# Moving the compression branch into the first projection, spreading modulation tiles, and merging combination with the second normalisation

**Trace summary.** How to read it: one execution, slowest core, us unless ns; L and a number is a source line. 1 busy time by engine, 2 the same in 40 slices (tenths; PEclk the granted TensorE clock), 3 DMA queues, 4 the chain that set the end, 5 groups by cost and what they waited for, 6 DMA issues and landing times. The chain is left out here.

```text
span 3838.6 us, 39707 instructions
## 1 busy us (share of the span) xinstructions
PE 3383.1 (88%) x13912; PEld 2336.3 (61%) x13912; DVE 2909.8 (76%) x4717; ACT 1386.3 (36%) x1678; POOL 720.4 (19%) x720
## 2 busy tenths in 40 slices
PE   7979969999999999993889999878888888888876
PEld 4757757777777777772768687644344443443432
DVE  4566668999999999995788254378888888888885
ACT  2223436777777777772213343111111111111110
POOL 0000001000000000001000010034444444444442
PEclk9957989999999999996899989989999999999999
DMA  5343038999999999994323302299999999999997
GB/s 198 99 168 115 10 126 307 381 367 374 373 366 378 370 369 378 366 371 162 98 77 110 99 1 99 80 377 417 421 415 407 421 413 414 411 420 416 406 421 326
DMA packets 253621, 1106.23 MB, mean 288 GB/s; under 512 B 21233, under 2 KB 30577, under 8 KB 187601
## 3 DMA queue, kind: packets, MB, share of 16 engines
q1 hardware_dynamic: 166130, 521.50, 37.5%
q0 software_dynamic: 80640, 562.07, 35.7%
q10 hardware_dynamic: 6720, 20.97, 1.4%
HBM read 1071.44 MB, written 33.03 MB: 288 GB/s over the span
## 5 line engine op out<-in xcount | busy, mean ns | idle before, releaser
L2298 PE MATMUL peer_acc<-peer_rows,peer_diag 128*128 128x512 f32 x2048 | 983.7, 629 | 218.0 <-DVE peer_diag L2450 217.2
L1634 DVE TENSOR_TENSOR moe_w_lo<-ring,moe_w_hi 128x2048 fp32r<-128x2048 f32 x384 | 861.7, 2286 | 49.4 <-ACT moe_w_hi L1550 49.4
L2298 PEld LDWEIGHTS peer_acc<-peer_rows,peer_diag 128*128 128x128 f32 x2048 | 390.9, 200 | 747.1 <-issue 413.9
L2233 POOL DMA_INDIRECT peer_rows<-in_peer_uv,peer_ids x512 | 578.6, 1130 | 930.4 <-PE peer_acc L2298 682.2
L1550 ACT ACTIVATE moe_w_hi<-ring 128x2048 fp32r<-128x2048 f32 x384 | 713.8, 1913 | 106.4 <-DMA ring<-in_exp_w 68.3
L2445 DVE CUSTOM_DVE_ANT_0 peer_rows<-peer_rows,peer_h 128x1024 f32<-128x1024 f32 x512 | 618.8, 1223 | 158.4 <-DMA peer_rows<-in_peer_uv,peer_ids 149.5
L2357 ACT ACTIVATE peer_gelu<-peer_dot 128x2 f32<-128x2 f32 x256 | 52.0, 203 | 1130.6 <-DVE peer_dot L2445 1130.5
L1413 POOL COPY moe_col<-slots 128x1 uint32 (+1 forms) x32 | 53.0, 1658 | 1068.9 <-PE moe_tp L1442 973.1
L2450 DVE TENSOR_SCALAR peer_diag<-consts_sb,peer_gelu,peer_gates 128x128 f32<-128x128 f32 x512 | 161.5, 389 | 68.3 <-ACT peer_gelu L2357 67.1
L241 DVE TENSOR_TENSOR mix_lo<-ring,mix_hi 128x2048 fp32r<-128x2048 f32 (+1 forms) x56 | 125.6, 2257 | 76.1 <-ACT mix_hi L232 75.4
L1459 PE MATMUL moe_yp<-moe_w_hi,moe_hidt_hi 128*128 128x512 f32 x512 | 168.2, 409 | 2.1 <-DVE moe_hidt_lo L1629 2.1
(11 more groups left out here) (447 smaller groups left out, 5822.5 us busy)
## 6 DMA issues: line engine op xcount, KB each, us to landing
ring<-in_exp_w SPq DMA_DIRECT2D x384, 1024.0 KB, 7.1
ring<-in_w_in SPq DMA_DIRECT2D x38, 1024.0 KB, 5.2
ring<-in_ada_w SPq DMA_DIRECT2D x16, 1024.0 KB, 7.6
y_rows<-moe_y ACTq DMA_DIRECT2D x32, 512.0 KB, 6.9
ring<-in_ada_w SPq DMA_DIRECT2D x4, 2048.0 KB, 17.9
ring<-in_w_out SPq DMA_DIRECT2D x8, 1024.0 KB, 5.0
ring<-in_peer_wq SPq DMA_DIRECT2D x4, 2048.0 KB, 18.5
peer_rows<-in_peer_uv,peer_ids POOLq DMA_INDIRECT x512, 12.6
```

Of the source, the lines that this page charges most:

```text
L1634: nc.vector.tensor_tensor(w_lo[:, slot, :], env.ring[:, slot, :], w_hi[:, slot, :].bitcast(F32), ALU.subtract).then_inc(lo_done, 1)
L2233: nc.gpsimd.indirect_dma_start(rows[:, n % SL, :], None, d["peer_uv"], bass.IndirectOffsetOnAxis(ids[:, u % 4, s:s + 1], 0)).then_inc(gath ...
L2298: last = nc.tensor.matmul(acc[:, t % 2, q, :], diag[:, n % SL], rows[:, n % SL, D + q * W:D + (q + 1) * W], start=first, stop=final)
```

**Timings so far.**

- median of 3 executions: 3841.49 us
- the profiled execution's own time: 3840.8 us
- its span: 3838.6 us
- mean granted TensorE clock: 0.934
- TensorE matmul busy: 3383.1 us (88%)
- TensorE weight load busy: 2336.3 us (61%)
- VectorE busy: 2909.8 us (76%)
- ScalarE busy: 1386.3 us (36%)
- GpSimd busy: 720.4 us (19%)

**Reference program.**

```python
cond = jax.nn.silu(c)
mod = (cond @ ada_w[l] + ada_b[l])[:, None, :]
sh1, sc1, g1, sh2, sc2, g2 = jnp.split(mod, 6, axis=-1)
h = rms_norm(x, ln1_g[l]) * (1.0 + sc1) + sh1
x = x + g1 * hybrid_mixer(h, w_in[l], w_out[l], ...)   # projection, compressed + selected + window attention
h = rms_norm(x, ln2_g[l]) * (1.0 + sc2) + sh2
x = x + g2 * sparse_moe(h, ...)                        # 4 of 32 experts for each row
# second block
h = rmsnorm(x, norm1_g)
z = h @ w_in                                           # convolution branch, forgetting attention, gates
```

**Modification.** The compression branch moves into the projection's stage: its transposes, position products, hidden layer, output and key transposes stand between half tiles of the projection on TensorE. The tiles are taken in the order 1, 0, 2, 3, 4, 5, since tile 1 holds the branch's inputs. Four modulation tiles are summed in this stage, from loads into unused parts of `z`, and four in attention, one operation in two of three steps. The final sums over partitions of all eight are in the output stage. Rounding and splitting of the output weights is cut into quarters. `combine` and `norm_split` become one stage that works by tiles of 128 rows; two of the four splits of the first weights move into the convolution's stage. The gates' sigmoid is the last instruction of ScalarE in the projection's stage.

```diff
+ORDER = (1, 0, 2, 3, 4, 5)
+def project_and_compress(env, mod, c_act, ht, z, kct, vc, gs, pieces):
...
+            for i in range(4):
+                half_load(i)
+            pieces.load_tile(sp, d["w_in"], ORDER[2] * W, cols[ORDER[2]])
+            for i in range(4, 8):
+                half_load(i)
             for c in range(2):
+                sp.dma_start(w1[:, c], d["cmp_w1"][c].rearrange("(a r) m -> r a m", r=P)).then_inc(w1_landed, 16)
+            for q in range(3, len(cols)):
+                pieces.load_tile(sp, d["w_in"], ORDER[q] * W, cols[ORDER[q]])
 
         @block.tensor
         def _(pe):
+            def turn_rows(n):
+                pe.wait_ge(doubled, n + 1)
+                if n >= 2:
+                    pe.wait_ge(low_moved, n - 1)
+                    pe.wait_ge(high_moved, n - 1)
                 for t in range(NT):
+                    last = nc.tensor.transpose(turned[:, n % 2, t * P:(t + 1) * P], twice[:, n, t].rearrange("p r e -> p (r e)"), env.const("ident"))
                 last.then_inc(turn, 1)
...
+            tiles.multiply(pe, ht)
+            tiles.multiply(pe, ht, freed, 0)
+            turn_rows(0)
+            turn_rows(1)
+            tiles.half(pe, ht, 0, freed, NT)
+            turn_rows(2)
+            turn_rows(3)
+            tiles.half(pe, ht, 1)
+            tiles.half(pe, ht, 0, freed, 2 * NT)
+            position()
+            hide(0)
+            tiles.half(pe, ht, 1)
+            hide(1)
+            tiles.half(pe, ht, 0, freed, 3 * NT)
+            widen()
+            tiles.half(pe, ht, 1)
+            tiles.half(pe, ht, 0, freed, 4 * NT)
+            turn_keys()
+            tiles.half(pe, ht, 1)
...
         @block.vector
...
+            for i in range(3):
+                sum_half(i)
+            for q, j in enumerate(ORDER):
+                if q == 1:
+                    dve.wait_ge(freed, NT)
+                    for n in range(2 * GROUPS):
+                        c0 = (C_KC, C_VC)[n // GROUPS] + n % GROUPS * HD
+                        nc.vector.tensor_copy(twice[:, n], z[:, :, c0:c0 + HD].unsqueeze(2).to_broadcast([P, NT, 2, HD])).then_inc(doubled, 1)
+                    for i in range(5, 8):
+                        sum_half(i)
+                if q == 2:
+                    for n in range(2 * GROUPS):
+                        keep_high(n)
+                if q == 3:
+                    dve.wait_ge(poss, 1)
+                    nc.vector.tensor_copy(bias[:], pps).then_inc(bias_ok, 1)
+                if q == 4:
+                    keys()
+                    scale_keys()
...
+                if of_tile(j):
+                    dve.wait_ge(freed, NT * (q + 1))
+                    square_sums(j)
+                if q + 2 < len(cols):
+                    for m in range(2):
+                        pieces.split(dve)
+                scale_heads(j)
+                if q == 0:
+                    for i in range(3, 5):
+                        sum_half(i)
...
     def act_between(act, g):
-        if g in (33, 37, 41, 45):
-            pieces.round(act)
+        if 52 <= g < 84 and g % 2 == 0:
+            pieces.round_part(act, (g - 52) // 2 % 4)
 
     def dve_between(dve, g):
-        if g in (4, 8, 12, 16):
-            n, half = divmod(g // 4 - 1, 2)
-            modulate(env, pieces, dve, step, mod, c_act, 6 + n, 6, (half,))
-        if g in (34, 38, 42, 46):
-            pieces.split(dve)
+        if 6 <= g < 48 + 6 and g % 3:
+            at, k = divmod((g - 6) // 3 * 2 + g % 3 - 1, 4)
+            modulate_op(env, pieces, dve, step, mod, c_act, EARLY_TILES + at // 2, at % 2, k, at)
+        if 60 <= g < 92 and g % 2 == 0:
+            pieces.split_part(dve, (g - 60) // 2 % 4)
...
+def combine_and_norm(env, gate, dest, y_dram, g_row, got_rows, ht, pieces, gain, first_loads):
...
+        @block.gpsimd
+        def _(pool):
+            for n in range(NT * TOP_K):
+                nc.gpsimd.indirect_dma_start(row(n), None, y_dram, bass.IndirectOffsetOnAxis(dest[:, n:n + 1], 0)).then_inc(got[n // TOP_K], 16)
...
+            for t in range(NT):
+                own = h(t)
+                dve.wait_ge(got[t], 16 * TOP_K)
+                dve.wait_ge(first, t + 1)
+                for k in range(1, TOP_K):
+                    chain(nc.vector.scalar_tensor_tensor(own, row(t * TOP_K + k), gate[:, t, k:k + 1], own, ALU.mult, ALU.add))
+                    if t == 1 and k == 1:
+                        dve.wait_ge(landed, 16)
+                        normalise(0)
+                    if t > 1 and k == 1:
+                        normalise(t - 1)
+                        rest(t - 2)
+                chain(nc.vector.tensor_tensor(own, own, g_row, ALU.mult))
+                nc.vector.tensor_tensor(env.x[:, t, :], env.x[:, t, :], own, ALU.add).then_inc(added, 1)
+            pieces.split(dve)
+            normalise(NT - 1)
+            rest(NT - 2)
+            pieces.split(dve)
+            rest(NT - 1)
...
             dve.wait_ge(landed, 32)
+            for c in range(2):
+                pieces.split(dve)
             glu_of(0)
```

More of the change, by code:

```diff
@@ L242, in split, with round_part, split_part @@
                                          ).then_inc(self.lo_done, 1)
+    def round_part(self, act, q):
+        i, parts, cols = self.of_pe[self.rounds]
+        n = parts * cols // 4
+        cut = slice(q * n, (q + 1) * n)
+        if q == 0:
+            act.wait_ge(self.landed[i % RAW], 16 * (i // RAW + 1))
+            act.wait_ge(self.used, self.rounds - RAW + 1)
+        ins = self.env.nc.scalar.activation(self.hi[:, self.rounds % RAW, cut], self.raw[:, i % RAW, cut], ACT.Copy)
+        if q == 3:
+            ins.then_inc(self.hi_done, 1)
+            self.rounds += 1
+    def split_part(self, dve, q):
+        m = self.splits
+        i, parts, cols = self.of_pe[m]
+        n = parts * cols // 4
+        cut = slice(q * n, (q + 1) * n)
+        if q == 0:
+            dve.wait_ge(self.hi_done, m + 1)
+        ins = self.env.nc.vector.tensor_tensor(self.lo[:, i % RAW, cut], self.raw[:, i % RAW, cut], self.hi[:, m % RAW, cut].bitcast(F32), ALU.subtract)
+        if q == 3:
+            ins.then_inc(self.lo_done, 1)
+            self.splits += 1
     def take(self, pe):
@@ L304, with modulate_op @@
 LATER = tuple(range(4, 12))
+EARLY_TILES = 4
 def ada_tile(j):
     return slice(j * W, (j + 1) * W)
-def modulate(env, pieces, dve, step, mod, c_act, n, first=0, halves=(0, 1)):
+def modulate_op(env, pieces, dve, step, mod, c_act, n, half, k, at):
     own = mod[:, ada_tile(LATER[n])]
-    for half in halves:
-        w = pieces.take_raw(dve)
+    if k == 0:
+        pieces.now = pieces.take_raw(dve)
         if half:
[L318 to L324, removed]
+            dve.wait_ge(pieces.summed, 2 * (n - EARLY_TILES) + 1)
+    else:
+        dve.wait_ge(step, 3 * at + k)
+    ins = env.nc.vector.scalar_tensor_tensor(own, pieces.now[:, k, :], c_act[:, 4 * half + k:4 * half + k + 1], own, ALU.mult, ALU.add)
+    ins.then_inc(step if k < 3 else pieces.summed, 1)
 def first_norm(env, mod, c_act, ht, z, pieces):
@@ L361, in _ @@
             sp.wait_ge(env.w_used, 2)
-            pieces.load_tile(sp, d["w_in"], W)
+            pieces.load_tile(sp, d["w_in"], ORDER[1] * W)
         @block.gpsimd
@@ L438, in _ @@
             turn_rows(1)
[L441 to L452, removed]
@@ L464, in in_projection @@
+        a_landed = [sem(f"a_landed{i}") for i in range(2)]
         block = ctx.enter_context(nc.Block())
@@ L466, in in_projection @@
         tiles = Tiles(nc, pieces, acc, done)
-        parts = ((C_QN, 8, 0), (C_KS, 2, 1), (C_KW, 2, 1), (C_QM, 8, 2), (C_KM, 8, 3))
-        last_tile = lambda i: (parts[i][0] + parts[i][1] * HD - 1) // W
+        low, high = slice(0, HD), slice(HD, P)
+        parts = ((C_KS, 2, 1), (C_QN, 8, 0), (C_KW, 2, 1), (C_QM, 8, 2), (C_KM, 8, 3))
+        of_tile = lambda j: [i for i, (c0, heads, _) in enumerate(parts) if (c0 + heads * HD - 1) // W == j]
+        first_ms = lambda i: sum(heads for _, heads, _ in parts[:i])
@@ L471, in _, with half_load @@
         @block.sync
         def _(sp):
+            def half_load(i):
+                n, half = i // 2, i % 2
+                if i >= 2:
+                    sp.wait_ge(a_summed, i - 1)
+                sp.dma_start(half_tile[half], d["ada_w"][half * W:(half + 1) * W, LATER[n] * W:(LATER[n] + 1) * W].rearrange("(k p) n -> p k n", p=P)
+                             ).then_inc(a_landed[half], 16)
             for i, name in enumerate(("nsa_q_gain", "nsa_k_gain", "moba_q_gain", "moba_k_gain")):
@@ L474, in _ @@
                 sp.dma_start(gains[:, i, :], d[name].partition_broadcast(P)).then_inc(landed, 16)
[L475 to L478, removed]
+            for rows in (low, high):
+                sp.dma_start(pos[rows], d["cmp_pos"].rearrange("e (c l) -> e c l", c=2)).then_inc(small_landed, 16)
+            sp.dma_start(w2[:], d["cmp_w2"].rearrange("c m e -> m c e")).then_inc(small_landed, 16)
```

(160 more changed lines are left out.)

238 lines of the change are left out of this document (70 added, 168 removed).

**Outcome.** Change in run time: -0.56%.

The changed kernel took 3822.64 us (median of 5 executions, 3820.61 to 3823.38) beside 3839.79 us of the kernel before on the same chip: ratio 0.9944, 95% interval 0.9925 to 0.9963. Measured once more later it took 3822.97 us, ratio 0.9943 (0.9920 to 0.9965). It is faster, by 17 us, where 40 us were forecast, and lies above the range of 3782 to 3816 us. (Ratio and interval stand as recorded; the quotient of the two medians is 0.9955.) Two executions of the kernel of experiment 3 (3920.41 and 4317.1 us, at mean clocks of 0.915 and 0.729) count as disturbed and stand outside its median and its ratio.

The account below looks back on a forecast made before the run. Bound by stages running one after another, not by one engine. 3841.5 - 30 (projection) - 10 (combination and normalisation) - 4 (first attention's clock) + 2 (output stage) = 3799.5 us; predicted 3800 us, range 3782 to 3816.

Parts of the forecast that it names:

- what the branch costs inside the projection: Compression branch moved into the projection: 30 us of cost set against 60 us before attention, leaving 30 us saved.
- a wait of TensorE for the third transposed block: Projection: 10 us for TensorE waiting on third and fourth transposed block, whose bank VectorE empties after squares and splits.
- its own work at the full clock: Projection: TensorE's branch work with the transposes, expected at full clock, about 15 us in all.
- the tail: End of the projection stage with the branch in it: 5 us added.
- Combination and normalisation: First product to first convolution matmul, 58.0 us before: 10 us saved, from 14 us less 4 us.
- the overlap: Combination and normalisation overlapped, two of four splits put behind the first convolution matmuls: saves about 14 us.
- weight loads that compete with the gather: Combination and normalisation: weight loads now competing with the gather give 4 us back.
- The output stage: Output stage: pays 2 us for two more sums.
- The first attention: First attention: may win 4 us of clock coming out of a busy projection; its first 51.5 us ran at 0.60.
- the single modulation operations: First attention: two more modulation tiles on VectorE, about 12 us of work in single operations, no net cost.

Follow-up runs that it names:

- experiment 3: Changed kernel with `combine`, `norm_split` and the four splits put back as in the kernel before: 3823.69 us (median of 8 executions), ratio 0.9954.

**Why the prediction was wrong, in its terms.**

The forecast was 3800 us, faster by 40 us; measured was 3822.6 us against 3839.8 us, faster by 17 us. Its direction held, its sum did not.

**The main cause.** The kernel is faster, first, since the compression branch is now done inside the projection: both together became 11.7 us shorter (188.4 to 176.7 us in the profiles). That is all that is left of 60 us between projection and attention, because the branch makes the projection 48.6 us longer (176.7 us, where it had been 128.1 us by itself). With the branch's first copies out of the transposed blocks put early in the queues of ScalarE and VectorE the stage took 154.3 us, with the matmuls of the position table left out 161.3 us, with both 141.4 us: 35.3 us of the 48.6 us are these two costs. Second, the profiled execution of the changed kernel has a second attention of 117.6 us, where that of the kernel before has 130.3 us. The profiles give no ground to put that down to the change. The same changed program, executed again, had 130.2 us there and took 3833.8 us; its span was then only 6.8 us below that of the kernel before (3838.6 to 3831.8 us). So the 17 us come as near to the 40 us as they do in part by luck.

**The step that failed: what the branch costs inside the projection.** It was put at 30 us, of which 10 us a wait of TensorE for the third transposed block, 15 us its own work at the full clock, and 5 us the tail. It cost 48.6 us. The tail was about 3 us (the last product starts at 233.4 us, attention at 236.5 us); the other two terms were far too low.
- The wait was named rightly, cause included, and was 19.0 us, not 10. VectorE could have made the copy from 117.5 us, when the last modulation half had left its place, and reached it at 137.4 us. It was clear that squares and splits come first; what was left out is that the splits themselves waited for weights (ScalarE stood 16.6 us for a load until 124.3 us, issued at 114.4 us only, behind modulation halves and the compression weights) and that the scaling of eight heads (6 us) comes ahead of the copy too. The low clock behind the wait made the first products slower; with the copies early the stage became 22.4 us shorter. The Trainium skill ("TensorE: Matmul & The Clock Gate", section "Architectural detail: the array is 16× 32×32, not 1× 128×128") calls the queues of ScalarE and VectorE strictly first in, first out. The trace agrees: a copy of 0.65 us that could have run at 117.5 us stood in VectorE's queue until 137.4 us.
- The work was to run at the full clock, and it did not: TensorE's instructions for the branch took 25.5 us instead of 15 us. The products of the position table, 64 records with one column each, took 10.8 us, as in the stage of before (10.7 us), and the clock fell from 1.00 to 0.50 among them though TensorE shows busy without a gap. The first half of the hidden layer behind them took 7.1 us, the second, later and at the full clock, 3.7 us. With the copies early, and thus no pause before, the clock still fell there (0.75 in 145 to 172 us); without the products it stayed at 1.00. They cost 15.4 us in all, as much as had been put down for all of TensorE's work on the branch.

**Combination and normalisation: 10 us forecast, 3 us found.** The forecast was 14 us by the overlap, less 4 us for weight loads that compete with the gather. The second term came out at its size: VectorE's first operation on gathered rows comes 14.0 us after the first gather is issued instead of 10.0 us, 1.15 us of it ScalarE's scaling. The overlap was put too high: from that operation to the first convolution matmul it took 50.1 us instead of 58.0 us, 7.9 us less and not 14 us. Twice VectorE waits (4.6 and 3.3 us) for a square root, to which ScalarE comes only behind the rounding of a weight piece that it had to wait for. With the two stages put back as they were, the part from the first gather to the convolution took 67.0 us against 64.1 us.

**The output stage: 2 us forecast, 5.8 us found.** Only TensorE's two more sums were counted. ScalarE's moves of them stand ahead of the first row tile's square root, and TensorE issues the sums late; VectorE waited 8.3 us. With the moves behind the square root the stage took 105.1 us instead of 109.2 us (103.4 us before).

**The first attention: 4 us of clock forecast, nothing found.** The two profiles of the changed program show 232.3 and 232.6 us, the kernel before 231.1 us, and the clock of the first 51.5 us was 0.64 instead of 0.60. Whether the single modulation operations that VectorE makes there cost something cannot be said: with the same instructions in it this stage took 223.0 to 249.4 us over the runs.

**Not in the sum at all: the second attention.** It lies behind every edit, and 12.7 us came from it in the first profile. The Trainium skill (same page, section "What's actually happening") says that the activity window which sets the clock is free-running and does not reset when a kernel starts, so that the moment of the transition moves. It puts this at ±500 ns. The two executions of one program show that the moment moves, but by far more: the clock stayed at the lower level for some 14 us in the one and some 37 us in the other. What moves it so far stays open. Open is also why the profile of the kernel before shows the long form: 26 of its 36 executions took 3837 to 3844 us, eight up to 3864 us, two 3826 and 3828 us, and no profile tells them apart. So it is not shown either that the change has no part in how often the short form comes.

**What to carry to other kernels.**

Work that is moved into a busy stage is not free on the engine that sets that stage: count its own time there, at the clock that the rows show for it, and walk through the in-order queue of every engine that must answer within the stage, with what each entry itself waits for. A copy that another engine waits for belongs in the queue at the moment when its input is there, ahead of work that only later tiles need. Before a gain is put down to an edit, compare the stages whose instructions the edit leaves alone: here one of them moved by 12.7 us, as much as the projection gained.

**What was not expected of the hardware.**

TensorE's granted clock fell to half during 64 single-column products that show it busy throughout (10.70 us busy of 10.70 us; mean clock 0.65, from 1.00 at the start to 0.50 from 168 us on):

```profile
163.80:174.50 10.70, 10.70 (x66) 10.69 (x64) 1.06 (x4) 0.00 (x0) 0.00 (x0) 0.65 0.21 55
```

And one and the same program had second attentions of 117.6 and 130.2 us in two executions, by the time at which the clock rose again; over kernels with the same instructions there, the first attention took 223.0 to 249.4 us, at mean clocks of 0.85 and 0.75.
